# A dense product without a reader in every item of the first block's attention

### Which function is being tuned?

```python
def first_block(x, c, positions, w_ada, ...):
    mod = jnp.einsum('bd,de->be', jax.nn.silu(c), w_ada[l]) + b_ada[l]
    shift, scale, gate = jnp.split(mod, 3, axis=-1)
    ...
    outs, lses = zip(*[dilated_attention(qh, kh, vh, w, d) for (w, d) in DILATED_PATTERNS])
    wts = jax.nn.softmax(jnp.stack(lses, axis=0), axis=0)
    att = jnp.einsum('pbhs,pbhsd->bhsd', wts, jnp.stack(outs, axis=0))
    yb = att.transpose(0, 2, 1, 3).reshape(B, S, D_ATT).astype(x.dtype) * jax.nn.silu(gb)
    yb = rms_norm(yb, norm_att[l])
```

### What was edited?

Every turn of the attention's pipeline gets one product of the identity (128x128) with a 128x512 slice of `HT`, written to PSUM bank 4, which nothing reads afterwards. The ring of scores and transposes gives up bank 4 and has four banks left.

```diff
-ABANK = (0, 1, 2, 3, 4)
+ABANK = (0, 1, 2, 3)
 OBANK = (5, 6)
...
                         T.tr(ps["pt1", x - 2][:, c4(j)], Pb[(x - 2) % 3][:, c4(j)], ident)
                     T.then_inc("pt1", x - 2)
                 ada_tensor(*next(steps), MBANK)
+                T.mm(PSUM[:, 4, :], ident, HT[:, x % 8, :], True, True)
                 if x % 8 == 4 and x > 8:
                     att_gated_tensor((x - 12) // 8)
                 if 0 <= x - 3 < len(IT1):
```

### Where does the old version spend its time?

The page is one execution under the profiler, slowest core; times in us unless marked ns, Lnnn a source line. Parts: engine busy times, 40 slices in busy tenths (PEclk is TensorE's granted clock), DMA queues, the critical chain, the costliest instruction groups (busy, mean ns, idle before and its releaser), DMA issues.

```text
span 2031.1 us, 37564 instructions
## 1 busy us (share of the span) xinstructions
PE 1775.0 (87%) x16718; PEld 954.7 (47%) x16718; DVE 813.8 (40%) x1431; ACT 482.1 (24%) x898; POOL 108.3 (5%) x152
## 2 busy tenths in 40 slices
PE   5999999889998999878988999899978977777784
PEld 3444565444546555445655666554443332333331
DVE  3752232355626556344454454334462211111112
ACT  3610333221116512344434431113010000000001
POOL 0000000010000000110000000000010100000001
PEclk8999955999998999988998997989988999999997
DMA  9121543452110030131121121246567999999996
GB/s 392 44 83 51 215 150 124 177 209 105 42 48 36 1 119 0 72 112 50 56 74 55 60 66 34 96 161 246 217 251 304 427 425 427 425 426 426 428 418 262
DMA packets 52231, 371.46 MB, mean 183 GB/s; under 512 B 8552, under 2 KB 8800, under 8 KB 33504
## 3 DMA queue, kind: packets, MB, share of 16 engines
q1 hardware_dynamic: 38624, 319.89, 39.3%
q0 software_dynamic: 13440, 49.11, 6.7%
HBM read 345.85 MB, written 31.51 MB: 186 GB/s over the span
## 4 chain that ended last, share of the span: by engine, by line
PE 68%; DMA 17%; DVE 8%; ACT 5%; issue 2%; POOL 0%; SPq 0%; DVEq 0%; ACTq 0%; POOLq 0%
PE psum L204 65%; DMA arena<-in_w 15%; ACT arena L201 4%; DVE arena L151 3%; PE psum L207 3%; DVE arena L161 1%; ACT L201 1%; DVE arena L181 1%; DMA arena<-in_norm_post 1%; DVE arena L189 0%; DVE arena L156 0%; DMA arena<-in_subln 0%; DVE arena L177 0%; DVE arena L165 0%; DMA arena<-yd 0%
## 5 line engine op out<-in xcount | busy, mean ns | idle before, releaser
L204 PE MATMUL psum<-arena 32*32 32x16 f32 (+11 forms) x16066 | 1687.1, 313 | 213.2 <-DMA arena<-in_w 79.3
L204 PEld LDWEIGHTS psum<-arena 32*32 32x32 f32 (+5 forms) x16066 | 878.6, 139 | 965.7 <-issue 797.2
L201 ACT ACTIVATE arena<-psum 128x512 f32<-128x512 f32 (+5 forms) x329 | 168.8, 513 | 1114.6 <-PE psum L204 873.1
L151 DVE TENSOR_TENSOR arena<-arena,psum 128x512 f32<-128x512 f32 (+3 forms) x128 | 64.9, 507 | 422.5 <-PE psum L204 218.4
L151 DVE TENSOR_TENSOR arena<-arena 128x512 f32<-128x512 f32 (+10 forms) x328 | 199.7, 609 | 48.0 <-DMA arena<-in_norm_post 12.3
L151 DVE TENSOR_TENSOR arena<-psum,arena 128x128 f32<-128x128 f32 (+3 forms) x148 | 69.6, 470 | 332.8 <-PE psum L204 307.8
L201 ACT ACTIVATE arena<-arena 128x512 f32<-128x512 f32 (+10 forms) x242 | 134.4, 555 | 258.5 <-DVE arena L151 97.6
L161 DVE SCALAR_TENSOR_TENSOR arena<-arena 128x512 f32<-128x512 f32 (+7 forms) x162 | 116.0, 716 | 47.3 <-ACT arena L201 41.8
L207 PE MATMUL psum<-arena 128*128 128x128 f32 x652 | 106.8, 302 | 16.2 <-DVE arena L165 5.2
L201 ACT ACTIVATE arena<-psum,arena 128x128 f32<-128x128 f32 (+3 forms) x157 | 82.4, 525 | 148.4 <-PE psum L204 124.8
L207 PEld LDWEIGHTS psum<-arena 128*128 128x128 f32 x652 | 78.4, 152 | 83.1 <-issue 56.0
(11 more groups left out here) (47 smaller groups left out, 150.7 us busy)
## 6 DMA issues: line engine op xcount, KB each, us to landing
arena<-in_w SPq DMA_DIRECT2D x131, 2048.0 KB, 32.4
arena<-in_w SPq DMA_DIRECT2D x48, 256.0 KB, 3.0
arena<-kd POOLq DMA_DIRECT2D x28, 256.0 KB, 3.9
gd<-arena SPq DMA_DIRECT2D x24, 256.0 KB, 3.1
arena<-gd SPq DMA_DIRECT2D x24, 256.0 KB, 8.1
arena<-in_w POOLq DMA_DIRECT2D x2, 2048.0 KB, 10.1
fd<-arena POOLq DMA_DIRECT2D x8, 512.0 KB, 3.8
arena<-in_w SPq DMA_DIRECT2D x4, 1024.0 KB, 26.7
```

The lines of the kernel that those rows point to most:

```text
L151: return self.ends(self.e.tensor_tensor(out, a, b, op))
L201: return self.ends(self.e.activation(out, a, func, **kw))
L204: return self.ends(self.e.matmul(out, lhs, rhs, start=start, stop=stop))
```

### How long did it take before?

| | |
|---|---|
| median of 3 runs | 2030.43 us (2019.99 to 2030.75) |
| profiled execution | 2032.93 us, span 2031.1 us |
| TensorE matmul busy | 1775.0 us (87%) |
| VectorE, ScalarE busy | 813.8 us (40%), 482.1 us (24%) |
| mean granted TensorE clock | 0.921 of full speed |
| attention of the first block | about 228 to 360 us of the span |

### What happened to the run time?

The kernel now needs 0.68% more time.

The changed kernel takes 1.0068 times the time of the kernel before (95% interval 1.0044 to 1.0092): medians 2036.20 us and 2021.09 us, 20 runs each. The prediction was 2023 us, slightly faster; it came out slower. Both kernels scatter widely (2017 to 2044 us before, 2026 to 2051 us after), so the medians differ by about 15 us and the ratio says 14 us, with 5 us of doubt either way. Ratios here compare only executions within 1.5% of the fastest of the same kernel. The profiled executions have spans of 2031.1 us before and 2042.6 us after, 11.5 us apart.

The account below looks back on a forecast made before the run. TensorE was taken to set the pace; clock gain, products, pauses and clock falls summed as -42 + 30 - 1 + 6 = -7 us, giving 2023 us, range 2009 to 2068 us.

Parts of the forecast that it names:

- the clock would fall in the pauses and rise again between them: Attention's block ends: clock falls three times, rises again within several microseconds, losing about 2 us each time.
- The rival forecast: Attention: clock stays low once fallen, all 35 products are added cost, about 2073 us; slower by over 0.5% had chance 0.33.
- 46 us of added cost: Attention, clock unchanged: 12 items pay 0.86 us and some 20 of the other 23 pay 1.7 us, about +46 us.
- Three falls: Pauses at the attention's block ends: the clock falls in each, losing about 2 us each time, +6 us in the sum.
- one product costs 0.86 us at full clock: Each added 128x512 product in the attention leaves two records of 0.43 us; the 35 at full clock cost 30 us.
- The doubling to 1.7 us at half clock: An added product in the attention costs 0.86 us at full clock and 1.7 us at half clock.
- The gain of 42 us from the clock: Attention, 254 to 346 us: some 85 us busy at half clock would be 43 us at full clock.
- its 85 us: TensorE's busy time at half clock from 254 to 346 us, taken to become 43 us at full clock.
- 1 us off for a product that would fall into pauses: Pause at each attention block's end is filled by one product alone; -1 us in the sum.
- a score product would wait longer in the pause: Attention's block ends, four banks: a score product waits for the eviction of the one two items earlier, after VectorE's normalisation.

### Why was the prediction wrong?

The prediction said 2023 us, about 7 us less than the 2030 us then known of the kernel before. The measured ratio is 1.0068 (1.0044 to 1.0092), 14 us slower.

**The main cause is a wait that the prediction didn't have.** Scores and transposes take PSUM banks in turn from a ring. Shortening the ring from five banks to four moved its 68th place, that of the transposes of the attention's last gated output, from bank 2 to bank 3, the bank that the first product of the output projection's second token block takes next. That product then had to wait for a copy which VectorE makes only after its work on the first token block. TensorE started it 12.6 us after VectorE's first multiplication there and not 3.3 us: 9.3 of the 11.5 us between the profiled executions. The prediction looked at the smaller ring only inside the attention, and took it that the later stages just move with the attention's end; it had nothing in its sum for the bank that the next stage finds. The same wait of 12.6 us came back with no dense product at all, when two banks of the five were swapped, and that kernel took 1.0077 of the time before (1.0027 to 1.0128). It shrank to 3.3 us with all products kept and the order of the four banks changed. It went away altogether with the transposes in another bank: that kernel took 0.9993 (0.9950 to 1.0036), and its median was 9.8 us under that of the changed kernel on the same chip, though it also loses a wait of 5.2 us that the kernel before had.

**That the clock would fall in the pauses and rise again between them was right.** The granted clock was 0.50 from 260 to 340 us before; after, read in steps of 1 or 2 us, it was 0.50 only from 265 to 271 us, from 299 to 302 us and from 330 to 336 us, and at or near 1.00 between. The rival forecast, that it would stay low and the time go to 2073 us, didn't come. (Its 46 us of added cost are 44 us by its own terms, 12 x 0.86 + 20 x 1.7.) Three falls were put at 6 us in all. TensorE was busy for some 13 of the low microseconds, and the turns measured below run in 0.55 of their half-clock time at full clock, so an estimate from these rows is 6 us as well. The three falls differ. In the third pause the clock fell within the wait of 5.2 us, and the burst behind it started at 0.50. In the first it fell at about 264.7 us, during the transposes behind a wait of 2.3 us. In the second TensorE waited 1.7 us and resumed at full clock at 296.6 us, and the clock fell only at about 298.8 us. With four banks and no dense product the clock stayed at 0.50 from 260 to 340 us, and in the kernel with two of five banks swapped it rose once, to a share of 0.80 from 280 to 290 us; in all five traces with dense products it was 0.90 to 1.00 there, so in these traces it was the products that brought it back.

**That one product costs 0.86 us at full clock was right.** It leaves two records (70 for 35 products, and 36 for the 18 of turns 11 to 28), and one record of this shape took 0.43 us. The doubling to 1.7 us at half clock can be read from the weight loads ahead of such records, in the output projection of the kernel before, at half and then at full clock:

```profile
382.79 0.34 PEld L204 LDWEIGHTS psum<-arena 128*128 128x128 f32 x1 [0.52 <-issue]
383.64 0.34 PEld L204 LDWEIGHTS psum<-arena 128*128 128x128 f32 x1 [0.52 <-issue]
384.49 0.34 PEld L204 LDWEIGHTS psum<-arena 128*128 128x128 f32 x1 [0.52 <-issue]
...
388.13 0.19 PEld L204 LDWEIGHTS psum<-arena 128*128 128x128 f32 x1 [0.24 <-issue]
388.56 0.19 PEld L204 LDWEIGHTS psum<-arena 128*128 128x128 f32 x1 [0.24 <-issue]
```

They start 0.85 us apart at a granted clock of 0.50 and 0.43 us apart at 1.00. Leaving 17 of the products out shortened the attention by 15.5 us, 0.91 us each. This is one trace of each kernel, and two traces of the attention with all 35 products, which differ in the order of the banks alone, differed by 3 us.

**The gain of 42 us from the clock was mis-sized.** It halved all of TensorE's busy time from 254 to 346 us. Nearly all of the gain came in the turns (steps of the attention's pipeline) between the first and the third pause: from turn 13 to turn 27 the attention went from 331.15 - 259.77 = 71.4 us to 326.52 - 271.75 = 54.8 us, 14 products included. With 12.0 us of products taken off, that is a gain of 28.6 us. The 16.0 us from turn 27 to turn 29, around the third pause, were counted as half-clock time to be halved; they became 16.2 us, since the wait grew from 3.7 to 5.2 us and the clock was down behind it as before. The turns outside, nearly all at full clock already, only paid: 11.6 us up to turn 13 and 5.2 us in the last turns. The sum over the attention is 11.6 - 16.6 + 0.2 + 5.2 = +0.4 us, where the forecast was -7 us. The measured length is 139.7 us against 139.3 us.

Two things account for the missing 7 us. The work doesn't halve: the run of a turn that took 4.06 us at half clock took 3.08 - 0.86 = 2.2 us at full clock, and one of 3.64 us took 2.87 - 0.86 = 2.0 us, so 0.55 of the time. The prediction had set 3.64 us against a run of 1.78 us that holds two records less. Over its 85 us this is an estimate of 4 us. And the waits grew: TensorE's pauses at the blocks' ends came to 2.30 + 0.80 + 1.67 + 5.15 = 9.92 us where they had been 2.53 + 1.29 + 3.74 = 7.56 us, 2.4 us more, where the prediction took 1 us off for a product that would fall into pauses.

**That a score product would wait longer in the pause, for want of a fifth bank, was right and small.** Four banks alone made the attention 1.5 us longer.

**Why the time then ended slower.** The attention gave nothing (0.4 us longer), the shared bank took 9.3 us, and the rest of the span differed by 1.8 us in these two executions. (Elsewhere the later stages of two single executions differed by some 6 us.) The ratio asks for about 3 us more than that, which is inside its interval. The timed effect of repairing the bank order alone is not resolved: that kernel came out at 1.0043 (1.0007 to 1.0080), an interval that overlaps the changed kernel's. The added 9.3 us are gone in its trace, but behind its third pause the clock stayed low longer, which cost about 3 us more. Nor did a second measurement of the changed kernel resolve its slowdown: it took 1.0038 (0.9994 to 1.0082) of the time before.

With the bank order repaired and the product kept only in turns 11 to 28, the attention took 124.2 us and the kernel 0.9962 (0.9924 to 1.0001). In these traces dense work bought clock where the clock was low, and nowhere else; that the kernel as a whole gets faster by it is not shown.

### What carries over to other kernels?

When PSUM banks are dealt out by rings, the length of one ring decides which bank its last user leaves to the next stage. Before changing it, write down the bank, the previous user and the engine that frees it for the first few tiles of the stage behind; a swap of two banks was worth a wait of 9 us in the traces here. Work added to raise a clock belongs, by these runs, only in the stretch where the rows show the low level: leaving out the 17 products outside it shortened the attention by 15.5 us, 0.91 us each. Read the granted clock beside a busy share of 100%: TensorE was busy throughout in both kernels' runs of a turn, of 4.06 us at 0.50 and of 3.08 us at 1.00, and the second held a dense product more.

### What was not expected of the hardware?

TensorE was busy in every microsecond and stayed at half clock: in the kernel before it was 10.00 us busy in every 10 us from 260 to 330 us, with 32-column products, 64-row score products and short transposes, at a granted clock of 0.50. The same turns with one 128x512 product in each were at 0.93 to 1.00 between the pauses. Nor did the low clock come in the same way each time: with an attention that differs only in the order of its banks, one execution had a share of 0.80 from 280 to 290 us where another had 0.50.
